# The first gate step in seven parts between the last attention steps, its weights loaded early

## The chip, the cores and the metric

The program runs on the 8 cores of one Trainium2 chip, each core with its own share of the work and no exchange between them. The metric is the device time of the slowest core in microseconds; before the change it is 2017.37 us (median of 3 runs, 2015.87 to 2022.57).

## The reference, cut to what matters

One layer: a projection of x gives q, k, v of a sliding-window attention A (16 query heads, 2 key/value heads, sinks) and of three dilated attentions B0, B1, B2 (8 query heads, 4 key/value heads), plus gates.

```python
ya = oa.reshape(n, l, A_WIDTH) * jax.nn.silu(za)
yb = ob.reshape(n, l, B_WIDTH) * jax.nn.silu(zb)
m = jax.nn.sigmoid(ga) * (ya @ w_br_a) + jax.nn.sigmoid(gb) * (yb @ w_br_b)
h = (DN_ALPHA * x + m @ w_out).astype(jnp.float32)
mu = jnp.mean(h, axis=-1, keepdims=True)
var = jnp.mean(jnp.square(h - mu), axis=-1, keepdims=True)
return ((h - mu) * lax.rsqrt(var + LN_EPS) * ln_g + ln_b).astype(x.dtype)
```

Here `ga`, `gb` are two further slices of x @ w_in, 2048 columns each. The sample group attends in addition to caches of the past.

## The kernel before, in words

Each core has 2048 prompt rows and 128 sample rows (17 tiles of 128 rows), and works in three stages.

**Attention.** The groups B2, B1, B0, A go one after the other, tile by tile. `make_plan` writes the order out by hand: the projection is cut into *pieces* (P, and for the SiLU gates Z or Z2, one step of 16 or 32 matmuls each) that are numbered, and every other step is put at a piece number with a priority. All engines walk through this one list, each doing its part of a step. The steps near the change:
- Z2 (L598): a gate piece of a pair of tiles; ScalarE then makes a sigmoid of it with three functions (L775, L778, L780), VectorE multiplies (L940, `zTA`) and so frees the bank `p_acc`.
- T (L624): transposes of a tile's k (one matmul) or q (four) into the single bank `p_tr`. VectorE copies k out (L946, `kT`), ScalarE q (L816, `qT`); only then may the next T start.
- QK, PV: one *block* of attention. TensorE makes the scores in `p_st` (L633), ScalarE the exponentials (L834, `PT`), VectorE masks them (L954), TensorE multiplies with v and with ones (L654, `p_ot`, `p_den`). `p_st` is single: a QK waits for the exponentials of the block before (`exped`).
- FIN, FINL, FINY: two blocks are one *unit* (half a tile's heads). VectorE adds up the denominator and copies the numerator out (L1038, L1039), which frees `p_ot` and `p_den` for the next unit (`fin_dve`); ScalarE makes the reciprocal (L850, L852); VectorE multiplies (L1054) and applies the gate (L1065, into `accD`, the place of ya0, or into `ytile`, which SyncE stores into `ya_s`). `y_done` counts these gates.
- CL, CQ, CP: load of a sample's cache into `cbk` from POOL's queue (L1164), its scores, its values (`p_cu`).

**Gate stage.** 80 steps (c, n): 16 column chunks c by 5 groups n of 4, 3, 3, 4, 3 tiles. A step has 44 matmuls with the weights `wch[c % 2]`: 16 for `p_ga` (L707), 16 for `p_gb` (L712), 8 for `p_ma` (L723: four from `ya0`, which lies in `accD`, four from `ya1`, read back from `ya_s`), 4 for `p_mb` (L728, from `yb`, which lies in `accN`). ScalarE takes two sigmoids, VectorE two products, POOL the sum. Step 0 uses the four banks p_acc0, p_acc1, p_tr, p_cu, and step 1 the banks of p_st, p_ot and p_den. `p_ga` and `p_gb` of step 0 are the four G0 steps (L610), already placed among the last attention steps. Its `p_ma` and `p_mb` stand at the start of `pe_output`, behind a wait for all gates of the attention (`y_done >= n_y`).

**Output stage.** `p_o` (L747), residual, LayerNorm, store.

`wch[0]` lies over memory that the attention uses for `qf`, `kvf` and `rt`, so it is loaded (L1247) after all tiles are packed and all key/value stores have landed.

Of the kernel before, what the change touches and what calls it, by code (L numbers as in the profile page):

```python
# [72 lines left out]
def make_plan():  # L73
# [76 lines left out]
    for t in tiles:  # L150
# [21 lines left out]
        last_full.append(t)  # L172
        i = max(i, cur)
# [7 lines left out]
        for hf in range(2 if g["isA"] else 1):  # L181
# [21 lines left out]
            cur = i + 4  # L203
# [77 lines left out]
    for h in range(4):  # L281
        put(len(pieces) + 1 + h, -1, op="G0", h=h, t=tiles[-1])
# [18 lines left out]
def build_program():  # L301
# [49 lines left out]
    with top:  # L351
# [168 lines left out]
        samp_tile = plan["samp"]  # L520

# [37 lines left out]
        def pe_attention(e):  # L559
            for st in steps:  # L560
# [1024 lines left out]
```

## Time and profile before

| | |
|---|---|
| median of 3 runs | 2017.37 us |
| the profiled execution | 2012.15 us, span 2010.6 us (core 6) |
| spans of the 8 cores | 1990.0 to 2010.6 us |
| PE busy | 1888.7 us, 94% of the span |
| DVE, ACT, POOL busy | 829.1, 541.1, 553.5 us |
| chain that ended last | PE 80%, DMA 9%, issue 3%, ACT 3% |
| attention stage / gate stage / output stage, core 6 | to 1111.9 us / 1116.7 to about 1764 us / to the end |

PE is TensorE's matmul work, PEld its weight loads, DVE VectorE, ACT ScalarE, POOL GpSimd, SP SyncE. A bracket behind a row of the timeline is the idle time of that engine just before it, and what ended it. PEclk is the clock granted to TensorE as a share of 2.4 GHz. A matmul's duration reaches over the start of the next one, so that lengths on PE are best read from one start to the next.

### The profile page before, as it was taken

To read this page: it belongs to the slowest core of one execution; us is meant where nothing else is said; L and a number is where in the kernel's file an instruction comes from. 1 tells how busy PE (TensorE), PEld (TensorE's weight loads), DVE (VectorE), ACT (ScalarE), POOL (GpSimd) and SP (SyncE) were. 2 spreads that over 40 slices of the span, in tenths; PEclk is the share of its full clock that TensorE was granted. 3 is DMA by queue.
4 is the path that set the end of the run, shared out by engine and by line. 5 is a ranking of instruction groups with operands and counts; after the bars stand their busy time and mean duration, and the time that the engine had idled before them with its cause. 6 is when DMAs were issued, how large, how long until landed. Compare 5 with 4: busy or idle time off the path is not lost.

```text
span 2010.6 us, 34407 instructions; the slowest of 8 cores (1990.0 to 2010.6 us)
## 1 busy us (share of the span) xinstructions
PE 1888.7 (94%) x12005; PEld 986.8 (49%) x12150; DVE 829.1 (41%) x1388; ACT 541.1 (27%) x816; POOL 553.5 (28%) x1176
## 2 busy tenths in 40 slices
PE   5899999999989979899997899999999999999997
PEld 1344444445555545555553455555555554544443
DVE  0344445554445425566664211111111111139877
ACT  0333332223434425455555211111111111100000
POOL 3455565554433432222231111111111111100000
PEclk9999999999999989999998899999999999999999
DMA  9868799779885757776527266557655653596632
GB/s 165 141 118 155 123 169 170 130 131 188 169 168 121 145 108 169 166 187 170 149 56 251 75 165 157 136 146 186 171 144 144 163 150 78 106 266 213 237 115 84
DMA packets 77574, 305.93 MB, mean 152 GB/s; under 512 B 17632, under 2 KB 36960, under 8 KB 66656
## 3 DMA queue, kind: packets, MB, share of 16 engines
q0 software_dynamic: 30384, 124.57, 37.9%
q10 hardware_dynamic: 3584, 89.27, 15.2%
q1 hardware_dynamic: 43440, 89.89, 13.8%
q8 instruction: 102, 1.67, 0.4%
q14 instruction: 64, 0.52, 0.1%
HBM read 383.82 MB, written 131.60 MB: 256 GB/s over the span
## 4 chain that ended last, share of the span: by engine, by line
PE 80%; DMA 9%; issue 3%; ACT 3%; POOL 2%; DVE 2%; ACTq 0%; DVEq 0%; POOLq 0%; SPq 0%
PE p_acc L576 23%; PE p_o L747 12%; PE p_ga L707 11%; PE p_gb L712 11%; PE p_ma L723 6%; PE p_acc L598 5%; DMA cbk<-ck_b 4%; PE p_mb L728 3%; PE p_ot L654 2%; PE p_tr L624 2%; DMA xT<-xt 2%; PE p_den L654 1%; DMA wch<-wch 1%; PE p_st L638 1%; ACT biasKV L775 1%
## 5 line engine op out<-in xcount | busy, mean ns | idle before, releaser
L576 PE MATMUL p_acc<-w,xT 128*128 128x512 bf16 (+1 forms) x2709 | 625.3, 376 | 41.5 <-DMA w<-w_b2kv 16.5
L576 PEld LDWEIGHTS p_acc<-w,xT 128*128 128x128 bf16 x2800 | 258.6, 99 | 310.4 <-issue 85.8
L1086 DVE TENSOR_TENSOR tA<-p_ma,sa 128x384 f32<-128x384 f32 (+1 forms) x80 | 48.9, 611 | 545.6 <-PE p_ma L723 545.6
L707 PE MATMUL p_ga<-xg,wch 128*128 128x384 bf16 (+1 forms) x1264 | 246.4, 348 | 3.0 <-DMA wch<-wch 3.0
L712 PE MATMUL p_gb<-xg,wch 128*128 128x384 bf16 (+1 forms) x1264 | 244.8, 347 | 0.0
L747 PE MATMUL p_o<-wo,mT 128*128 128x512 bf16 x1066 | 233.7, 379 | 2.2 <-DVE tB L1089 1.1
L834 ACT ACTIVATE PT<-p_st 128x1024 bf16<-128x1024 f32 x165 | 168.0, 1018 | 180.9 <-PE p_st L638 119.0
L598 PE MATMUL p_acc<-xT,w 128*128 128x256 bf16 x1536 | 183.1, 275 | 0.0
L1227 POOL TENSOR_TENSOR mo<-tA,tB 128x384 bf16<-128x384 f32 (+1 forms) x64 | 68.0, 1062 | 416.5 <-DVE tB L1089 416.5
L707 PEld LDWEIGHTS p_ga<-xg,wch 128*128 128x128 bf16 x1264 | 124.0, 98 | 112.7 <-issue 5.6
L954 DVE TENSOR_TENSOR PT<-PT,maskt 128x1024 bf16<-128x1024 bf16 x165 | 124.4, 754 | 128.1 <-ACT PT L834 126.5
L712 PEld LDWEIGHTS p_gb<-xg,wch 128*128 128x128 bf16 x1264 | 123.7, 98 | 108.2
L747 PEld LDWEIGHTS p_o<-wo,mT 128*128 128x128 bf16 x1088 | 106.4, 98 | 129.4 <-issue 1.2
L598 PEld LDWEIGHTS p_acc<-xT,w 128*128 128x128 bf16 x1536 | 146.5, 98 | 26.9 <-issue 9.1
L870 ACT ACTIVATE sa<-p_ga,bfm_sb 128x384 f32<-128x384 f32 (+1 forms) x80 | 49.8, 623 | 362.0 <-PE p_ga L707 362.0
L1200 POOL TENSOR_TENSOR rt<-kvf,cs_sb 128x64 f32<-128x64 f32 (+1 forms) x90 | 28.5, 317 | 426.4 <-PE p_tr L624 391.5
L920 DVE TENSOR_TENSOR kvf<-p_acc,biasKV 128x512 f32<-128x512 f32 (+1 forms) x90 | 57.2, 636 | 122.2 <-PE p_acc L576 114.5
L874 ACT ACTIVATE sbg<-p_gb,bfm_sb 128x384 f32<-128x384 f32 (+1 forms) x80 | 49.8, 623 | 183.0 <-PE p_gb L712 183.0
L816 ACT ACTIVATE qT<-p_tr 128x512 bf16<-128x512 f32 x85 | 51.3, 603 | 157.8 <-PE p_tr L624 157.7
L654 PE MATMUL p_ot<-PT,vt 128*64 128x256 bf16 (+1 forms) x528 | 79.6, 317 | 7.7 <-DVE PT L954 4.1
L920 DVE TENSOR_TENSOR qf<-p_acc,biasQ 128x512 f32<-128x512 f32 x85 | 58.7, 690 | 47.1 <-PE p_acc L576 36.4
L654 PE MATMUL p_den<-PT,ones 128*64 128x256 bf16 (+1 forms) x528 | 76.0, 303 | 0.0
(121 smaller groups left out, 1973.2 us busy)
## 6 DMA issues: line engine op xcount, KB each, us to landing
sst_b<-cache_b ACTq DMA_DIRECT2D x64, 1020.0 KB, 7.8
xT<-xt POOLq DMA_DIRECT2D x73, 512.0 KB, 9.0
wch<-wch POOLq DMA_DIRECT2D x16, 1408.0 KB, 15.1
hs<-xo SPq DMA_DIRECT2D x17, 1024.0 KB, 8.5
cbk<-ck_b POOLq DMA_DIRECT2D x16, 1024.0 KB, 13.9
y<-hs SPq DMA_DIRECT2D x16, 1024.0 KB, 6.8
sst_b<-cache_b ACTq DMA_DIRECT2D x16, 1008.0 KB, 7.3
xs<-xT SPq DMA_DIRECT2D x17, 512.0 KB, 11.7
```

What stands on the lines that cost most here:

```text
L576: mm = e.matmul(p_acc[st["bank"]][:, 0:st["w"]], lhsT=xT[n % 4][:, k, :], rhs=wslot[st["slot"]][:, k, 0:st["w"]], start=(k == 0), stop=(k ...
L598: mm = e.matmul(p_acc[st["bank"]][:, j * 256:(j + 1) * 256], lhsT=wslot[st["slot"]][:, k, cw * 128:(cw + 1) * 128], rhs=xall[:, s0:s0 + 2, ...
L654: mm = e.matmul(ptile[64 * e2:64 * e2 + 64, cp * w:cp * w + w], lhsT=lhs, rhs=rhs, start=(st["b"] == 0 and cp == 0), stop=True, skip_group ...
L707: mm = e.matmul(pg[s][0][:, 0:nn], lhsT=w[:, k, :], rhs=x[:, :, k, :], start=(k == 0), stop=(k == 15))
L712: mm = e.matmul(pg[s][1][:, 0:nn], lhsT=w[:, 16 + k, :], rhs=x[:, :, k, :], start=(k == 0), stop=(k == 15))
L723: mm = e.matmul(pg[s][2][:, 0:nn], lhsT=w[:, 32 + k, :], rhs=y, start=(k == 0), stop=(k == 7))
L728: mm = e.matmul(pg[s][3][:, 0:nn], lhsT=w[:, 40 + k, :], rhs=yb[:, k, n0:n0 + nn], start=(k == 0), stop=(k == 3))
L747: mm = e.matmul(po[b][:], lhsT=mT[n % 2][:, k, tl * 128:(tl + 1) * 128], rhs=wo[cg][:, k, :], start=(k == 0), stop=(k == 15))
L834: e.activation(out=PT[st["u"] % 2][:], in_=p_st[:], func=AF.Exp, scale=SCALE).then_inc(exped, 1)
L920: e.tensor_tensor(out=dst, in0=p_acc[st["bank"]][:, 0:st["w"]], in1=bias, op=ALU.add).then_inc(acc_free[st["bank"]], 1)
L954: e.tensor_tensor(out=pt, in0=pt, in1=m, op=ALU.mult).then_inc(masked, 1)
L1227: e.tensor_tensor(out=mo[r % 3][:, 0:nn] if n else mT[0][:, c, :], in0=tA[s][:, 0:nn], in1=tB[s][:, 0:nn], op=ALU.add).then_inc(m_rdy, 1)
```

## The change

- `wch[0]` lies where `zTB`, `zTsB`, `sampNB`, `sampDB` (B0's z and samples) and the first quarter of `cbk` lay. A's cache units, of 256 columns each, stand by twos in the last two quarters of `cbk`. `wch[1]`, `hs[2..7]` and `mT[0]` move too.
- The load of `wch[0]` is a step WG of POOL at piece `a0 + 112`, behind a wait for B0's samples.
- G0 is seven steps, one after each of the last places: 0 and 1 are `p_ga`, 2 and 3 `p_gb`, 4 and 5 `p_ma`, 6 `p_mb`. Each waits only for its own bank and data. Step 0 of the gate stage is left out of `pe_output`.
- Step 1 of the gate stage waits for the last exponentials (`exped`), in front of its `p_ma` for the last copy (`fin_dve`). The wait for all gates of the attention stands at step 3.
- The last tiles' T, QK and PV steps are moved one place earlier (`i -= 2`, `tr_at`, `cur = i + 3`).
- ScalarE's first sigmoid of the gate stage waits for the last cache scores and no longer for `y_done`.

```diff
@@ make_plan
+        if t is tiles[-1]:
+            i -= 2
         if t["full_two_before"]:
             i = max(i, t["full_two_before"]["qk_end"] + 1)
...
         last_full.append(t)
+        if t in tiles[-2:]:
+            i = t["tr_at"][1] + 2
         i = max(i, cur)
...
-            cur = i + 4
+            cur = i + (3 if t is tiles[-1] or t is tiles[-2] and hf else 4)
...
+        if nm == "A":
+            return (s % 4, 2 + s % 4 / 2, 2 + s % 4 / 2 + 0.5)
...
-    for h in range(4):
-        put(len(pieces) + 1 + h, -1, op="G0", h=h, t=tiles[-1])
+    for h in range(7):
+        put(len(pieces) + h, 2.7, op="G0", h=h, t=tiles[-1])
+    put(a0 + 112, 8, op="WG", t=tiles[-1])
@@ pe_attention, G0
+                    h, n0, nn = st["h"], *gate_groups[0]
+                    if h == 0:
                         e.wait_ge(wch_in[0], 16)
                         e.wait_ge(xg_in[0], 16 * tiles_of[0][1])
                         e.wait_ge(acc_free[0], plan["use"][0])
+                    elif h == 2:
                         e.wait_ge(acc_free[1], plan["use"][1])
+                    elif h == 4:
+                        e.wait_ge(tr_free, plan["count"]["tr"])
+                        e.wait_ge(y_done, G["A"]["tiles"][2 + 9]["units"][0]["y"])
+                    elif h == 5:
+                        e.wait_ge(ya1_in[0], 16)
+                    elif h == 6:
+                        e.wait_ge(c_fin, C_A)
...
@@ pe_output
-                if it == 0:
-                    e.wait_ge(tr_free, plan["count"]["tr"])
-                    e.wait_ge(c_fin, C_A)
+                if it == 1:
+                    e.wait_ge(exped, plan["count"]["u"])
...
                 if it == 1:
                     e.wait_ge(fin_dve, units[-1]["fd"])
+                if it == 3:
                     e.wait_ge(y_done, n_y)
                     e.wait_ge(ya1_in[1], 16)
@@ act_output
                 if it == 0:
-                    e.wait_ge(y_done, n_y)
+                    e.wait_ge(cq_done, C_A)
@@ pool_attention, pool_program
+                elif op == "WG":
+                    e.wait_ge(y_done, b0_sfin["y"])
+                    e.dma_start(out=wch[0][:], in_=wch_d[0].rearrange("p (k n) -> p k n", k=44)).then_inc(wch_in[0], 16)
...
-            e.dma_start(out=wch[0][:], in_=wch_d[0].rearrange("p (k n) -> p k n", k=44)).then_inc(wch_in[0], 16)
             e.wait_ge(y_done, n_y)
             e.dma_start(out=wch[1][:], in_=wch_d[1].rearrange("p (k n) -> p k n", k=44)).then_inc(wch_in[1], 16)
```

The next two fences show TensorE's order from the last but one Z2 step on, before the change. Columns: the line, the operation, output <- inputs, shape, count. A PV is four rows, `p_ot`, `p_den`, `p_ot`, `p_den`.

```order
L598 MATMUL p_acc<-xT,w_55 128x256 x16
L633 MATMUL p_st<-qT_92,kT 128x512 x2
L624 MATMUL p_tr<-maskt,qkb 128x128 x4
L654 MATMUL p_ot<-PT_88,vt 64x512
L654 MATMUL p_den<-PT_88,ones 64x512
L654 MATMUL p_ot<-PT_88,vt 64x512
L654 MATMUL p_den<-PT_88,ones 64x512
L610 MATMUL p_ga<-xg_59,wch_106 128x512 x8
L633 MATMUL p_st<-qT_92,kT 128x512 x2
L624 MATMUL p_tr<-maskt,qkb 128x128 x4
L610 MATMUL p_ga<-xg_59,wch_106 128x512 x8
```

The same place after the change, from the last Z2 step (the upper L611 here) to the first matmuls of the gate (L633).

```order
L611 MATMUL p_acc<-xT,w_55 128x256 x16
L666 MATMUL p_st<-qT_92,kT 128x512 x2
L657 MATMUL p_tr<-maskt,qkb 128x128 x4
L687 MATMUL p_ot<-PT_89,vt 64x512
L687 MATMUL p_den<-PT_89,ones 64x512
L687 MATMUL p_ot<-PT_89,vt 64x512
L687 MATMUL p_den<-PT_89,ones 64x512
L666 MATMUL p_st<-qT_93,kT 128x512 x2
L633 MATMUL p_ga<-xg_59,wch_109 128x512 x16
```

A further PV and a further QK now stand ahead of `p_ga`: 6 PVs are left behind the last Z2 step in place of 7, and `p_ga` comes in one run of 16.

The end of the attention on TensorE, before: from the last QK to step 1 of the gate stage (L707).

```order
L633 MATMUL p_st<-qT_93,kT 128x512 x2
L654 MATMUL p_ot<-PT_89,vt 64x512
L654 MATMUL p_den<-PT_89,ones 64x512
L654 MATMUL p_ot<-PT_89,vt 64x512
L654 MATMUL p_den<-PT_89,ones 64x512
L654 MATMUL p_ot<-PT_88,vt 64x512
L654 MATMUL p_den<-PT_88,ones 64x512
L654 MATMUL p_ot<-PT_88,vt 64x512
L654 MATMUL p_den<-PT_88,ones 64x512
L723 MATMUL p_ma<-accD,wch_106 128x512 x4
L723 MATMUL p_ma<-ya_108,wch_106 128x512 x4
L728 MATMUL p_mb<-accN,wch_106 128x512 x4
```

The same place after, from the last QK on; the row ahead of it is `p_ma` from `accD`, one PV earlier still.

```order
L666 MATMUL p_st<-qT_93,kT 128x512 x2
L639 MATMUL p_ma<-ya_106,wch_109 128x512 x4
L687 MATMUL p_ot<-PT_89,vt 64x512
L687 MATMUL p_den<-PT_89,ones 64x512
L687 MATMUL p_ot<-PT_89,vt 64x512
L687 MATMUL p_den<-PT_89,ones 64x512
L644 MATMUL p_mb<-accN,wch_109 128x512 x4
L687 MATMUL p_ot<-PT_88,vt 64x512
L687 MATMUL p_den<-PT_88,ones 64x512
L687 MATMUL p_ot<-PT_88,vt 64x512
L687 MATMUL p_den<-PT_88,ones 64x512
L737 MATMUL p_ga<-xg_60,wch_109 128x384 x16
```

`p_ma` and `p_mb` of step 0 stand between the last PVs, and step 1 follows the last PV at once.

VectorE around the last tile's k, before and after:

```order
L1054 TENSOR_TENSOR nsum<-nsum,dsum 128x512
L1065 TENSOR_TENSOR ytile_74<-nsum,zTA 128x512
L954 TENSOR_TENSOR PT_89<-PT_89,maskt 128x1024
L940 SCALAR_TENSOR_TENSOR zTA<-p_acc,bfm_sb,biasKV_98 128x2x128 x2
L954 TENSOR_TENSOR PT_88<-PT_88,maskt 128x1024
L946 CAST kT<-p_tr 128x128
```

```order
L970 SCALAR_TENSOR_TENSOR zTA<-p_acc,bfm_sb,biasKV_98 128x2x128 x2
L1084 TENSOR_TENSOR nsum<-nsum,dsum 128x512
L1095 TENSOR_TENSOR ytile_74<-nsum,zTA 128x512
L984 TENSOR_TENSOR PT_88<-PT_88,maskt 128x1024
L976 CAST kT<-p_tr 128x128
L970 SCALAR_TENSOR_TENSOR zTA<-p_acc,bfm_sb,biasKV_98 128x2x128 x2
```

The copy `kT` keeps a gate product and a mask ahead of it; on TensorE the T of that tile's k, and the last T behind it, stand two Z2 steps earlier than before.

## Rows read from the trace of the kernel before

**Rows 1.** The span of each core and its mean granted clock.

```profile
core 6: 2010.6 us, clock 0.981
core 7: 1990.3 us, clock 0.987
```

**Rows 2.** PE timeline, core 6: start us, us, operation, [idle before <-releaser].

```profile
1080.04 0.39 PE L654 MATMUL p_den<-PT,ones 128*64 128x512 bf16 x2
1088.76 3.57 PE L610 MATMUL p_ga<-xg,wch 128*128 128x512 bf16 x8 [8.33 <-DMA wch<-wch]
...
1092.95 1.89 PE L610 MATMUL p_ga<-xg,wch 128*128 128x512 bf16 x8
1094.77 0.41 PE L654 MATMUL p_ot<-PT,vt 128*64 128x512 bf16 x2
...
1095.33 1.90 PE L610 MATMUL p_gb<-xg,wch 128*128 128x512 bf16 x8
...
1101.67 0.41 PE L654 MATMUL p_ot<-PT,vt 128*64 128x512 bf16 x2 [1.41 <-DVE nsum L1039]
...
1103.32 0.61 PE L633 MATMUL p_st<-qT,kT 64*128 64x512 bf16 x2 [1.02 <-ACT PT L834]
1104.87 0.64 PE L654 MATMUL p_ot<-PT,vt 128*64 128x512 bf16 x2 [0.94 <-DVE PT L954]
...
1107.66 0.64 PE L654 MATMUL p_ot<-PT,vt 128*64 128x512 bf16 x2 [1.18 <-DVE nsum L1039]
...
1110.80 0.64 PE L654 MATMUL p_ot<-PT,vt 128*64 128x512 bf16 x2 [2.07 <-DVE PT L954]
...
1116.67 1.49 PE L723 MATMUL p_ma<-accD,wch 128*128 128x512 bf16 x3 [4.81 <-DVE ytile L1065]
...
1120.63 2.76 PE L707 MATMUL p_ga<-xg,wch 128*128 128x384 bf16 x16
```

**Rows 3.** Stretches: length, busy of PE, PEld, DVE, ACT, POOL; PEclk, DMA share, GB/s.

```profile
983.00:999.00 16.00, 13.53 (x113) 9.12 (x112) 8.37 (x21) 11.59 (x21) 1.27 (x4) 1.00 0.65 150
1080.00:1088.00 8.00, 0.42 (x4) 0.00 (x0) 4.12 (x7) 4.12 (x7) 0.00 (x0) 0.65 0.96 228
...
1104.00:1112.00 8.00, 3.75 (x14) 0.76 (x14) 4.69 (x8) 3.19 (x4) 0.00 (x0) 0.50 0.09 18
```

**Rows 4.** ACT timeline, core 6, around the last Z2 step.

```profile
1079.37 0.84 ACT L775 ACTIVATE biasKV<-p_acc,nbfm 128x256 f32<-128x256 f32 x2 [1.91 <-PE p_acc L598]
...
1081.56 1.00 ACT L834 ACTIVATE PT<-p_st 128x1024 bf16<-128x1024 f32 x1
```

**Rows 5.** DVE timeline, core 6, the same stretch and the last gate.

```profile
1073.30 0.88 DVE L940 SCALAR_TENSOR_TENSOR zTA<-p_acc,bfm_sb,biasKV 128x256 bf16<-128x256 f32 x2 [3.19 <-ACT biasKV L780]
...
1075.69 0.68 DVE L954 TENSOR_TENSOR PT<-PT,maskt 128x1024 bf16<-128x1024 bf16 x1
...
1078.17 0.28 DVE L946 CAST kT<-p_tr 128x128 bf16<-128x128 f32 x1
...
1115.35 0.69 DVE L1065 TENSOR_TENSOR ytile<-nsum,zTA 128x512 bf16<-128x512 f32 x1 [0.31 <-DVE nsum L1054]
```

**Rows 6.** POOL timeline, SP timeline: DMA issues near the change.

```profile
982.84 1.13 POOL L1164 DMA_DIRECT2D cbk<-ck_a  x2
...
1079.61 0.57 SPq L1297 DMA_DIRECT2D ya<-ya_s  x1
```

**Rows 7.** Chain of waits (start us, us to landing); DMA issues (KB, us to landing).

```profile
547.40 29.55 DMA cbk<-ck_b
...
1073.07 15.24 DMA wch<-wch
...
ya<-ya_s SPq DMA_DIRECT2D x1, 1536.0 KB, 14.6
```

**Rows 8.** PE timelines, core 6: a cache step, and a later wait.

```profile
1014.58 0.23 PE L670 MATMUL p_cu<-qbd,cbk 128*128 128x64 bf16 x2
...
1689.99 5.24 PE L707 MATMUL p_ga<-xg,wch 128*128 128x512 bf16 x16 [2.99 <-DMA wch<-wch]
```

More of the change, by code:

```diff
@@ L166, in make_plan @@
             t["tr"].append(st)
+            t["tr_at"].append(i)
             i += gap
@@ L428, in build_program @@
         mo = [sb(f"mo{i}", [128, 512], BF16, nxt()) for i in range(3)]
-        mT0_at = nxt()
-        mT = [sb("mT0", [128, 16, 512], BF16, mT0_at), sb("mT1", [128, 16, 512], BF16, R5 + 16384)]
-        hs = [sb(f"hs{i}", [128, DM], F32, R5 + 8192 * i if i < 2 else R6 + 8192 * i) for i in range(8)]
+        assert nxt() <= wch0_at
+        hs = [sb(f"hs{i}", [128, DM], F32, R5 + 8192 * i if i < 2 else hs_at + 8192 * (i - 2)) for i in range(8)]
+        assert BASE + nxt() <= 229344
         lng, lnb = sb("lng", [128, DM], F32, R6), sb("lnb", [128, DM], F32, R6 + 8192)
-        assert R6 + 8192 * 8 <= mT0_at and BASE + mT0_at + 16384 <= 229344
         with ExitStack() as s:
@@ L520, in build_program @@
         samp_tile = plan["samp"]
+        b0_sfin = next(st for st in steps if st["op"] == "SFIN" and st["t"] is samp_tile["B0"])
         bg_big = [("B2", s, 8 + 510 * k, 510) for s in range(NSAMP) for k in range(4)] + [("B1", s, 8, 504) for s in range(NSAMP)]
@@ L602, in pe_attention @@
                 elif op == "G0":
-                    which, half = divmod(st["h"], 2)
-                    if st["h"] == 0:
+                    h, n0, nn = st["h"], *gate_groups[0]
+                    if h == 0:
                         e.wait_ge(wch_in[0], 16)
@@ L607, in pe_attention @@
                         e.wait_ge(acc_free[0], plan["use"][0])
+                    elif h == 2:
                         e.wait_ge(acc_free[1], plan["use"][1])
-                    for k in range(8 * half, 8 * half + 8):
-                        mm = e.matmul(pg[0][which][:], lhsT=wch[0][:, 16 * which + k, :], rhs=xg[0][:, :, k, :], start=(k == 0), stop=(k == 15))
-                    if half:
-                        mm.then_inc(g_full[which][0], 1)
+                    elif h == 4:
[5 more added lines that the diff above has]
+                        e.wait_ge(c_fin, C_A)
+                    if h < 4:
+                        which, half = divmod(h, 2)
+                        for k in range(8 * half, 8 * half + 8):
+                            mm = e.matmul(pg[0][which][:], lhsT=wch[0][:, 16 * which + k, :], rhs=xg[0][:, :, k, :], start=(k == 0), stop=(k == 15))
+                        if half:
+                            mm.then_inc(g_full[which][0], 1)
+                    elif h < 6:
+                        for k in range(4 * (h - 4), 4 * (h - 4) + 4):
+                            y = ya0[:, k, n0:n0 + nn] if k < 4 else ya1[:, k - 4, n0:n0 + nn]
+                            mm = e.matmul(pg[0][2][:, 0:nn], lhsT=wch[0][:, 32 + k, :], rhs=y, start=(k == 0), stop=(k == 7))
+                        if h == 5:
+                            mm.then_inc(g_full[2][0], 1)
+                    else:
+                        for k in range(4):
+                            mm = e.matmul(pg[0][3][:, 0:nn], lhsT=wch[0][:, 40 + k, :], rhs=yb[:, k, n0:n0 + nn], start=(k == 0), stop=(k == 3))
+                        mm.then_inc(g_full[3][0], 1)
                 elif op == "T":
@@ L688, in pe_output @@
             for it, (c, n) in enumerate(gate_seq):
+                if it == 0:
+                    continue
                 n0, nn = gate_groups[n]
```

38 lines of the change are left out of this document (19 added, 19 removed).

## The prediction

> **What bounds the kernel now.** I read the spans of the cores first. The reader is to see two kinds of cores, 2010.6 us and 1990.3 us [rows 1]; the slower kind sets the metric, so every time below is core 6's. The page says that PE is busy for 94% and that the chain of waits is 80% PE. So the bound is TensorE, and a gain has to come out of TensorE's idle time or its low clock. The timeline of PE around the end of the attention shows where there is some [rows 2]: PE ends a PV at 1080.43 us and then stands for 8.33 us until `wch[0]` has landed. From 1101.67 us on six more waits follow: 1.41, 1.02, 0.94, 1.18, 2.07 and 4.81 us, and step 1 of the gate stage begins at 1120.63 us. The stretches tell the same: 0.42 of 8 us busy from 1080, 3.75 of 8 us from 1104 at half the clock [rows 3]. Last I followed both sides of it. Ahead of it, the load of `wch[0]` leaves at 1073.07 us and takes 15.24 us [rows 7]. Behind it the gate stage is one unbroken row of matmuls, so whatever step 1 gains in its start, the end gains too. The next wait for a DMA is the 2.99 us at 1689.99 us [rows 8]; that load is issued once TensorE has finished the step before, so it moves along with TensorE and gives nothing back.
>
> **The change part by part: what goes away.**
> (1) The wait for `wch[0]`: 8.33 us [rows 2]. The load is issued at about 984 us instead [rows 6], and with 15.24 us to landing [rows 7] it is there at about 1000 us, 80 us before its use.
> (2) The low clock behind that wait: the first 8 `p_ga` take 3.57 us, the next 8 take 1.89 us [rows 2]: 1.7 us.
> (3) The six waits of the tail: 1.41 + 1.02 + 0.94 + 1.18 + 2.07 + 4.81 = 11.4 us [rows 2]. They are there because behind `p_gb` TensorE has only attention left, and each block goes through ScalarE (1.00 us), VectorE (0.68 us) and, per unit, two further VectorE operations before the next PV. The change lays 20 of the 44 matmuls of step 0 (8 of `p_gb`, all `p_ma` and `p_mb`) into these gaps. The 4.81 us were for the last gate (`ytile`, ending at 1116.04 us [rows 5]); step 0 needs only older rows of y, and step 1 doesn't wait for it either.
> (4) The low clock of the tail: three PVs start 1104.87, 1107.66, 1110.80 us with `p_ot` at 0.64 us against 0.41 us, and a full PV is 1.00 us against 0.56 us (1094.77 to 1095.33): 1.3 us. Two QKs at 0.61 against 0.39: 0.4 us. The 12 matmuls from 1116.67 to 1120.63 us take 3.96 us; at the pace of 1092.95 to 1094.77 us (8 in 1.82 us) they would take 2.7: 1.3 us. Together 3.0 us [rows 2].
> Sum of what goes: 8.3 + 1.7 + 11.4 + 3.0 = 24.4 us. PE work itself stays the same: 44 matmuls of step 0, the same Z2, QK and PV.
>
> **What comes.** I laid the new order out by hand from the first moved QK (1065.3 us) on, with the durations of rows 2, 4 and 5. Three waits appear:
> (a) The two T of the last tile stand two Z2 steps earlier, and the bank `p_tr` is single. The k transposes run at about 1070.4 us, and on VectorE the copy `kT` stands behind a `zTA` pair (0.88), a product, a gate and a mask (about 0.65 each from start to start) [rows 5]. The `zTA` can't start before ScalarE's sigmoid of that pair, about 1074.0 us; so `kT` ends at 1077.3 us (before: 1078.45). The q transposes would be reached at 1075.5 us: 1.8 us of waiting. From both sides: 0 if VectorE is ahead of my layout by that much, 3 us if the sigmoid comes a further exponential (1.00 us) later.
> (b) Behind the last Z2 step (ends at 1081.8 us in the layout; before, ScalarE began on it at 1079.37) ScalarE needs 2.2 us from the sigmoid's first to the exponentials' start (1079.37 to 1081.56), and 1.00 us for those [rows 4]. The QK now in front of `p_ga` waits for them until 1085.3 us, while TensorE has finished its PV at 1082.9: 2.4 us. Before, `p_ga` stood in front of that QK and would have covered it. Bounds: 1.4 to 3.4 us, one exponential either way.
> (c) One PV of the last units waits 0.4 us for the copy of the unit before; the others find 4 or 8 gate matmuls in front of them (0.9 or 1.8 us), enough for the mask. Bounds 0 and the 1.18 us that the like wait takes now [rows 2].
> Sum of what comes: 4.6 us, bounds 1.4 and 7.6. Net: 24.4 - 4.6 = 19.8 us, and the hand layout itself has step 1 at 1100.0 us against 1120.63, 20.6 us. I take 20.2 us ahead of the clock.
> (d) The clock. Of waits with a known sequel, the one of 2.99 us left 16 matmuls at 5.24 us [rows 8] where others take 3.6, 1.6 us lost; in the tail the clock was at half from 1103.32 us on, after waits of 1.41 and 1.02 us with little work between [rows 2]. The new wait of 2.4 us has dense work on both sides. I charge half of 1.6 us: 0.8 us. Bounds: 0, and 12 us (all 44 gate matmuls and six PVs at the half clock, 44 x 0.22 + 6 x 0.44).
>
> Edits at no cost, and what hides them. The load of `wch[0]` at 984 us falls into a stretch where the DMA engines are 65% busy at 150 GB/s and PE at full clock waits for no DMA [rows 3]; one load of a cache unit stands behind it in POOL's queue, for a step at 1014.58 us [rows 8], some 30 us later. POOL's wait for B0's samples is over by then, since all of B0 lies far ahead of it. That ScalarE's first sigmoid no longer waits for the last gate costs nothing either; it stands behind the last reciprocal in its own queue. `ya1` is the one to watch: issued at 1079.61 us [rows 6], it takes 14.6 us [rows 7], beside the `wch[0]` load that is gone afterwards. In the new order it goes out at about 1082.3 us and is needed at about 1096.5 us: with the full 14.6 us it would be 0.4 us late, with less company on the queues it is early. The second part of `ya1` is now for step 3, whose `p_ma` comes 21 us behind the start of step 1. The last gate ends 4.2 us behind the last PV (1111.86 to 1116.04) [rows 2, 5], the store some 2 us later, and with the 14.6 us of the first, larger part it would be there after 21 us: just in time, and earlier with fewer bytes. ScalarE's, VectorE's and POOL's part of step 0 starts some 5 us after step 1 now, and step 2 needs its first result after 7 us.
>
> **The sum.** 20.2 - 0.8 = 19.4 us off. The profiled execution has 2012.15 us, which lies 5.2 us under the median of the runs and 3.7 us under the fastest of the three: 2012.15 - 19.4 = 1992.8 us for an execution like it, 2017.37 - 19.4 = 1998.0 us for the median. Cores such as 7 have a smaller wait, but they are 20 us ahead and stay off the metric.
>
> **The rivals.**
> *The clock stays at half through the new tail.* The trace has this in the old tail: 0.50 granted from 1104 to 1112 us [rows 3], with 3.75 of 8 us busy. Against it: the new one has PE about 85% busy in the layout, and from 1092.95 us on the clock was full again after 8 dense matmuls. Price 12 us, of which the waits (b) and (c) swallow some 2 as they shrink: gain 9.5, time 2007.9 us. The Trainium skill ("TensorE: Matmul & The Clock Gate", section "A second HAM failure mode: psum-queue depth-cycling") has this as a rule: short idle times between groups of matmuls, coming often enough, make the clock swing between its two levels. By that rule the interleaving could defeat itself; the granted 0.50 from 1104 to 1112 us agrees with it, and whether the new tail is dense enough no row of before shows.
> *`ya1` comes late.* Then TensorE stops in the middle of step 0, with a PV and a QK queued behind. For: 14.6 us to landing is just the room there is. Against: a competing load is gone. If it takes 18.3 us, about 4 us: 2002 us.
> *Nothing to be measured.* The gain would have to be given back where the gate stage depends on a load: `wch[1]` or the second `ya1`, both after the last gate. `wch[1]` has 30 us of room, `ya1` 4 us; for a gain under 6 us it would have to land 18 us later than now. 2011 to 2020 us.
> *Slower.* The early `wch[0]` load blocks what is queued behind it at 984 us, the cache unit for 1014.58 us. Loads of cache units did take 29.55 us [rows 7], in stretches with full DMA engines; that is just on time. It costs from a landing of 30 us on, and makes the kernel slower by over 6 us only beyond 56 us (30 + 20 + 6); at 60 us: 2021 to 2024 us. No row of this stretch is near.
>
> **How the numbers follow.** Forecast 0.68 (its own range 1994 to 2001.5 us); half clock 0.15; `ya1` late 0.09; nothing measurable 0.05; slower 0.03. The range: below, all of 24.4 us and the lower bound of what comes, with a little spread of the medians: 1991.5 us. Above it takes in the late `ya1` and the cases with the clock at half for a part of the tail, up to a gain of 11.5 us: 2006 us. What is left out above is most of the full half-clock case and the last two. A median of this kernel can be told from no change beyond 0.3%, 6 us: faster 0.92, same 0.05, slower 0.03.
>
> **What would show it.** In the changed kernel's trace: `p_ga` of step 0 with no wait for `wch`; a wait of about 1.8 us ahead of the last four transposes, released by `kT`; one of about 2.4 us ahead of the QK before `p_ga`, released by the exponentials; no wait over 0.5 us between there and step 1; step 1 some 35 us behind the QK that now comes first (1065.3 us), that is 20 us earlier than now against the rest of the program; granted clock near 1 throughout. A wait for `ya1` ahead of the second half of `p_ma`, matmuls of 0.43 us in `p_ga`, or waits for cache units after 984 us would prove me wrong.

## The result: 1.0% faster, 20.2 us by the first ratio

After the change the kernel takes 1999.03 us (median of 4 runs, the fastest 1997.32 us), the kernel before on the same chip 2019.97 us (4 runs). One run of each, 2268.44 and 2239.9 us, was disturbed and is left out of the ratio, as such runs are in every ratio below; without them the medians are 1998.10 and 2017.37 us. The ratio is 0.99, interval 0.9871 to 0.993: 20.2 us off by the ratio. A second measurement of the same two kernels on another chip gave 0.9922 (0.9903 to 0.9941), 15.7 us off. The forecast was 19.4 us off and 1998.0 us. The profiled executions differ by less: 2010.6 us of span [rows 1] against 1998.4 us.

The spans of the same two cores, after:

```profile
core 6: 1998.4 us, clock 0.985
core 7: 1978.7 us, clock 0.989
```

The busy time of PE from the page before, then from the page after:

```profile
PE 1888.7 (94%) x12005; PEld 986.8 (49%) x12150; DVE 829.1 (41%) x1388; ACT 541.1 (27%) x816; POOL 553.5 (28%) x1176
```

```profile
PE 1895.6 (95%) x12150; PEld 985.5 (49%) x12150; DVE 828.7 (41%) x1388; ACT 540.5 (27%) x816; POOL 553.9 (28%) x1176
```

PE's busy time is 7 us longer than before, but the two can't be compared so closely: the page before lists 12005 matmuls beside 12150 weight loads, the page after 12150 of both, so 145 matmul records are missing from the trace of before. VectorE, ScalarE and POOL are within 1 us of what they were. What changed is where TensorE stands. The PE timeline after, core 6, start us, us, operation, [idle before <-releaser]; it answers to [rows 2] (the first row is the first of the last Z2 steps):

```profile
1065.18 1.91 PE L611 MATMUL p_acc<-xT,w 128*128 128x256 bf16 x16
...
1076.42 0.22 PE L657 MATMUL p_tr<-maskt,qkb 128*128 128x128 bf16 x1 [1.79 <-POOL vt L1218]
...
1081.61 0.38 PE L657 MATMUL p_tr<-maskt,qkb 128*128 128x128 bf16 x4 [0.43 <-DVE kT L976]
...
1086.97 0.39 PE L687 MATMUL p_den<-PT,ones 128*64 128x512 bf16 x2
1090.27 0.61 PE L666 MATMUL p_st<-qT,kT 64*128 64x512 bf16 x2 [2.91 <-ACT PT L864]
1090.82 4.90 PE L633 MATMUL p_ga<-xg,wch 128*128 128x512 bf16 x16
...
1096.53 1.90 PE L633 MATMUL p_gb<-xg,wch 128*128 128x512 bf16 x8
...
1102.81 1.04 PE L639 MATMUL p_ma<-ya,wch 128*128 128x512 bf16 x4
1104.29 0.41 PE L687 MATMUL p_ot<-PT,vt 128*64 128x512 bf16 x2 [0.44 <-DVE nsum L1069]
...
1106.37 2.77 PE L737 MATMUL p_ga<-xg,wch 128*128 128x384 bf16 x16
```

The reader is to see: no wait for `wch` ahead of `p_ga`, no wait for `ya`, and of the six waits of the old tail one of 0.44 us. Four waits are left, 1.79 + 0.43 + 2.91 + 0.44 = 5.6 us, where seven of 19.8 us stood (8.33 + 11.4). The stretches say the same, and they answer to [rows 3] (length, busy of PE, PEld, DVE, ACT, POOL; PEclk, DMA share, GB/s):

```profile
985.00:1010.00 25.00, 22.87 (x170) 13.51 (x168) 15.09 (x36) 14.79 (x25) 5.62 (x13) 1.00 1.06 201
...
1088.00:1096.00 8.00, 5.73 (x22) 2.10 (x22) 3.37 (x6) 3.54 (x5) 0.00 (x0) 0.79 0.99 373
1096.00:1104.00 8.00, 7.85 (x42) 2.68 (x38) 5.22 (x8) 4.16 (x6) 0.00 (x0) 1.00 0.85 299
```

From 985 to 1010 us, while the early load of `wch[0]` runs, PE is at the full clock and busy for 22.87 of 25 us. From 1096 us, in the new tail, PE is busy for 7.85 of 8 us at the full clock. The low clock is now in the stretch before, behind the 2.91 us.

**A measure on all eight cores.** A span also holds what the attention stage happened to wait for. In this execution core 6 stood 4.07 us later already at its first Z2 step (1065.18 us against 1061.11), ahead of all moved waits. The early load is not the cause: POOL issues a cache unit at 966.77 us before and at 970.95 us after, so the 4.2 us were there 17 us before the load went out. So below I take on each core, from its PE timeline, the distance from the first of the last Z2 steps to the start of step 1 ("section"), and to the start of step 2, which also holds a low clock left over for step 1.

| kernel | section, 8 cores, us | median to step 1 | median to step 2 | time against before |
|---|---|---|---|---|
| before | 55.28 to 61.93 | 58.95 | 66.10 | |
| after, first execution | 39.68 to 44.06 | 42.47 | 49.64 | 0.9900 (0.9871 to 0.9930) |
| after, second | 39.69 to 42.48 | 41.18 | 48.34 | 0.9922 (0.9903 to 0.9941) |

The section became 16.5 or 17.8 us shorter; on core 6 it is 59.52 against 41.19 us, 18.3 us. By the two ratios the time moved by 20.2 and 15.7 us. So the gain is in this section, and the rest of the program gives little back: from step 1 to the end core 6 needs 892.0 us (1106.37 to 1998.4) where it needed 890.0 (1120.63 to 2010.6). From step 1 to the end the middle of the eight cores needs 891.8 us, before 890.3 us. The later wait of [rows 8] is still there:

```profile
1675.38 3.61 PE L737 MATMUL p_ga<-xg,wch 128*128 128x512 bf16 x16 [2.63 <-DMA wch<-wch]
```

### The profile page after: what moved, and what is told of

It reads as the page before. It is cut to its first block, busy times and chain, and to the rows that moved or that the text cites. A ratio compares the mean times of both kernels' runs of the same rounds, so it can differ in the third digit from the quotient of the medians.

```text
span 1998.4 us, 34553 instructions; the slowest of 8 cores (1975.9 to 1998.4 us)
## 1 busy us (share of the span) xinstructions
PE 1895.6 (95%) x12150; PEld 985.5 (49%) x12150; DVE 828.7 (41%) x1388; ACT 540.5 (27%) x816; POOL 553.9 (28%) x1176
## 4 chain that ended last, share of the span: by engine, by line
PE 78%; DMA 11%; issue 3%; ACT 3%; POOL 3%; DVE 2%; ACTq 0%; DVEq 0%; POOLq 0%; SPq 0%
PE p_acc L589 23%; PE p_ga L737 11%; PE p_gb L742 11%; PE p_o L777 9%; PE p_ma L753 6%; PE p_acc L611 5%; DMA cbk<-ck_b 5%; PE p_mb L758 3%; PE p_ot L687 2%; PE p_tr L657 2%; DMA xT<-xt 1%; PE p_den L687 1%; DMA y<-hs 1%; PE p_st L671 1%; DMA w<-w_b2kv 1%
## 5 line engine op out<-in xcount | busy, mean ns | idle before, releaser
L589 PE MATMUL p_acc<-w,xT 128*128 128x512 bf16 (+1 forms) x2800 | 639.9, 375 | 30.4 <-DMA w<-w_b2kv 18.2
L611 PE MATMUL p_acc<-xT,w 128*128 128x256 bf16 x1536 | 183.4, 275 | 0.0
L611 PEld LDWEIGHTS p_acc<-xT,w 128*128 128x128 bf16 x1536 | 146.5, 98 | 27.1 <-issue 9.2
L657 PE MATMUL p_tr<-maskt,qkb 128*128 128x128 bf16 x502 | 57.7, 222 | 23.9 <-POOL vt L1218 22.6
```

What stands on the lines that cost most here:

```text
L589: mm = e.matmul(p_acc[st["bank"]][:, 0:st["w"]], lhsT=xT[n % 4][:, k, :], rhs=wslot[st["slot"]][:, k, 0:st["w"]], start=(k == 0), stop=(k ...
L611: mm = e.matmul(p_acc[st["bank"]][:, j * 256:(j + 1) * 256], lhsT=wslot[st["slot"]][:, k, cw * 128:(cw + 1) * 128], rhs=xall[:, s0:s0 + 2, ...
L657: mm = e.matmul(p_tr[:, j * 128:(j + 1) * 128], lhsT=qkb[:, c:c + 128], rhs=ident, start=True, stop=True)
```

## The experiments

Three sets of kernels, each set on one chip beside the kernel before (2014.59, 2019.86 and 2015.07 us there). Table of all of them, then one by one.

| kernel | time, us | ratio (interval) | median to step 1 | median to step 2 |
|---|---|---|---|---|
| e1, early load alone | 2008.83 | 0.9969 (0.9959 to 0.9980) | 52.26 | 59.41 |
| e2, change with late load | 1997.94 | 0.9923 (0.9904 to 0.9943) | 44.02 | 51.18 |
| e3, change without the moved T, QK, PV | 1995.47 | 0.9913 (0.9894 to 0.9933) | 40.82 | 49.88 |
| e4, change, step 1 behind the last gate | 2004.54 | 0.9957 (0.9944 to 0.9970) | 46.18 | 55.08 |
| e5, 12 `p_ga` ahead of the waiting QK | 1994.89 | 0.9884 (0.9869 to 0.9899) | 37.47 | 44.64 |
| e6, last k transpose one place later | 2003.41 | 0.9923 (0.9904 to 0.9941) | 42.57 | 49.73 |
| e7, e5 with last T one step later | 1993.29 | 0.9876 (0.9861 to 0.9891) | 36.33 | 43.49 |
| e8, e7 with `wch` behind the cache unit | 1990.27 | 0.9876 (0.9860 to 0.9893) | 36.33 | 43.50 |
| e9, change with a second early load | 2011.45, one run | none | 40.37 | 47.53 |

**e1: the early load alone.** The G0 steps, `pe_output` and the order are those of before; only the memory layout and the place of the load are the change's.

```diff
+    put(a0 + 112, 8, op="WG", t=tiles[-1])
...
+                elif op == "WG":
+                    e.wait_ge(y_done, b0_sfin["y"])
+                    e.dma_start(out=wch[0][:], in_=wch_d[0].rearrange("p (k n) -> p k n", k=44)).then_inc(wch_in[0], 16)
...
-            e.dma_start(out=wch[0][:], in_=wch_d[0].rearrange("p (k n) -> p k n", k=44)).then_inc(wch_in[0], 16)
```

> The kernel before with only the early load of wch[0] and its place in memory; TensorE's order is that of before, and p_ma and p_mb of step 0 stand behind the last gate. If the 8.33 us wait and the low clock behind it are worth what the sum says (8.3 + 1.7), and the rest of the tail stays: step 1 about 9.5 us earlier than before, 2019.97 - 9.5 = 2010.5 us, the waits of 1.4, 1.0, 0.9, 1.2, 2.1 and 4.8 us still there. If the 8.33 us hid waits for ScalarE and VectorE that now come to light, only 6 to 8 us.

Measured: 0.9969, 6.2 us off, and to step 2 6.7 us less. That is the second branch of the expectation. The wait for `wch` is gone from all cores, but another stands in its place. PE timeline of e1, core 3:

```profile
1085.06 3.22 PE L619 MATMUL p_ga<-xg,wch 128*128 128x512 bf16 x8 [2.42 <-DVE zTA L949]
...
1111.68 1.86 PE L732 MATMUL p_ma<-accD,wch 128*128 128x512 bf16 x4 [4.43 <-DVE ytile L1074]
```

`p_ga` writes into the bank of the last Z2 step and has to wait 2.42 us until VectorE has taken that out (`zTA`). That wait lay hidden under the 8.33 us. All six waits of the tail are there too, the last at 4.43 us. So term (1) of the sum was not 8.33 us but some 6 of it (8.33 - 2.42), and (2), the clock behind it, stays on four cores: there the first 8 `p_ga` take 3.22 to 3.55 us, on the other four 1.89 us, the full clock [rows 2]. The last row also corrects a size: here all four `p_ma` are on record (x4) and the wait is 4.43 us. In [rows 2] only three are (x3), and the missing one lengthens the wait to 4.81 us.

**e2: the change with the load at its old place.**

```diff
-    put(a0 + 112, 8, op="WG", t=tiles[-1])
...
+            e.dma_start(out=wch[0][:], in_=wch_d[0].rearrange("p (k n) -> p k n", k=44)).then_inc(wch_in[0], 16)
```

> The changed kernel with wch[0] loaded where it was before (behind the last stores of keys and values), to its new place in memory. If the terms add up, the 10 us of (1) and (2) are lost: about 2009 us. My layout says otherwise: in the new order TensorE is held up ahead of p_ga until about 1090.8 us anyway, and the load would leave at about 1076.8 us and land at about 1092 us: 1.2 us of waiting and up to 1.5 us more at the low clock, so 1 to 3 us slower than the changed kernel, 2000 to 2002 us.

Measured: 0.9923, and 1.5 to 2.8 us more to step 2 than the change itself (51.18 against 49.64 and 48.34). PE timeline of e2, core 5:

```profile
1086.08 0.61 PE L665 MATMUL p_st<-qT,kT 64*128 64x512 bf16 x2 [2.90 <-ACT PT L863]
1089.60 6.49 PE L632 MATMUL p_ga<-xg,wch 128*128 128x512 bf16 x16 [2.91 <-DMA wch<-wch]
```

The wait for `wch` comes back on four cores of eight, with 2.28 to 3.36 us, and not with the 4.9 to 9.4 us of before, because the new order has a further PV, and a QK with its wait of 2.9 us, in front of `p_ga`. The two parts together give less than their sum: to step 2, e1 gives 6.7 us, e2 14.9 us, and both 16.5 or 17.8 us. Nearly all of the gain is the order of the steps; the early load adds 1.5 to 3 us to it. Whether the load is worth anything on the metric can't be told from these times: the intervals of e2 and of the change overlap.

**e3: the moved T, QK and PV put back.**

```diff
-        if t is tiles[-1]:
-            i -= 2
...
-        if t in tiles[-2:]:
-            i = t["tr_at"][1] + 2
...
-            cur = i + (3 if t is tiles[-1] or t is tiles[-2] and hf else 4)
+            cur = i + 4
```

> The changed kernel without the moves in the plan (T, QK and PV of the last tiles where they were before); early load and seven G0 parts stay. Laid out by hand: no wait for POOL's packing, p_ga split around a QK covers the exponentials, but the last two PVs have no gate matmuls ahead of them and wait about 1.7 and 2.4 us; step 1 about 1.3 us earlier than in the changed kernel, 1997 to 1999 us. The other theory, that the moves are what keeps TensorE fed at the end, says 3 to 5 us slower, 2002 to 2004 us.

Measured: 0.9913, the same as with the moves. PE timeline of e3, core 0:

```profile
1082.25 0.39 PE L662 MATMUL p_st<-qT,kT 64*128 64x512 bf16 x2 [0.45 <-ACT PT L860]
...
1094.74 0.41 PE L683 MATMUL p_ot<-PT,vt 128*64 128x512 bf16 x2 [0.83 <-DVE PT L980]
...
1097.34 0.41 PE L683 MATMUL p_ot<-PT,vt 128*64 128x512 bf16 x2 [1.65 <-DVE nsum L1065]
...
1100.47 0.64 PE L683 MATMUL p_ot<-PT,vt 128*64 128x512 bf16 x2 [2.51 <-DVE PT L980]
...
1101.47 4.76 PE L733 MATMUL p_ga<-xg,wch 128*128 128x384 bf16 x16
```

Without the moves the waits at `vt` and `kT` don't exist, and the 2.91 us ahead of the QK are 0.45 us. In their place the end of the tail waits: 0.83, 1.65 and 2.51 us, and the last of these leaves step 1 at 4.76 us where 2.77 is usual. The section alone (40.82 us on all cores) makes e3 look 1 us better; with step 1 it is level (49.88 against 49.64 and 48.34). The moves shift some 5 us of waiting (0.83 + 1.65 + 2.51) from the end to the Z2 steps and win nothing to be measured by it.

**e4: step 1 waits for the last gate, as step 0's `p_ma` did before.**

```diff
                     e.wait_ge(exped, plan["count"]["u"])
+                    e.wait_ge(y_done, n_y)
```

> The changed kernel with one wait put back: step 1 of the gate stage waits for the last gate of the attention. If the 4.81 us of the old tail were a cost of their own: step 1 at the end of ytile, 4.8 us later than in the changed kernel, and up to 1.5 us at the low clock behind it: 2004 to 2006 us. If something else holds step 1 by then (ScalarE's sigmoids, the second part of ya1), under 2 us.

PE timeline of e4, core 1:

```profile
1106.50 4.72 PE L738 MATMUL p_ga<-xg,wch 128*128 128x384 bf16 x16 [4.91 <-DVE ytile L1096]
```

The wait is there with 4.91 us on all cores, against 4.43 us before where no record is missing, and on this core the first 16 matmuls of step 1 lose a further 1.95 us to the clock (4.72 against 2.77). To step 2 it costs 5.4 to 6.7 us against the change, in the time 7 to 11.5 us (ratio 0.9957 against 0.9922 and 0.9900; on its own chip e4 is 9 us above e3). So the moved wait for the gates is one of the larger parts of the gain, 5 to 7 us, and the last wait in (3), with its clock in (4), holds.

**The change a second time,** as the base of the second set:

> The changed kernel once more, as the partner of the three kernels beside it on the same chip: about 1998 us, 0.991 of before.

Measured: 0.9922 (0.9903 to 0.9941) and 41.18 us. This interval and that of the first pair overlap from 0.9903 to 0.9930.

**e5: cover for the QK that waits.** `p_ga` is cut 12 and 4, and the 12 stand in front of the QK, where before the change 8 stood. Both halves of `p_gb` and the first half of `p_ma` move up by one or two places with it.

```diff
-    for h in range(7):
-        put(len(pieces) + h, 2.7, op="G0", h=h, t=tiles[-1])
+    for h, (at_, prio) in enumerate(((0, 1.5), (0, 2.7), (0, 2.8), (2, 2.7), (3, 2.7), (5, 2.7), (6, 2.7))):
+        put(len(pieces) + at_, prio, op="G0", h=h, t=tiles[-1])
...
-                        for k in range(8 * half, 8 * half + 8):
+                        cut = (0, 12 if which == 0 else 8, 16)
+                        for k in range(cut[half], cut[half + 1]):
```

> The changed kernel with 12 of the 16 p_ga of step 0 ahead of the QK that waits 2.91 us for the exponentials, and the first 8 p_gb right behind that QK; nothing else. If the wait is what my layout says (TensorE had nothing else to do): the wait falls to about 0.2 us, the low clock behind it (16 p_ga in 4.9 us) goes too, from the moved QK's stretch to step 1 about 38 us in place of 39.7 to 44, so 4 us faster than the changed kernel, about 1994 us. If ScalarE's chain sets the end of the attention, the waits come back at the later PVs and it is under 1.5 us.

PE timeline of e5, core 6:

```profile
1088.28 2.76 PE L634 MATMUL p_ga<-xg,wch 128*128 128x512 bf16 x12
...
1091.28 0.39 PE L667 MATMUL p_st<-qT,kT 64*128 64x512 bf16 x2 [0.23 <-ACT PT L865]
...
1101.58 0.41 PE L688 MATMUL p_ot<-PT,vt 128*64 128x512 bf16 x2 [0.81 <-DVE nsum L1070]
```

The 2.91 us became 0.23 us and 12 `p_ga` take 2.76 us, the full clock. To step 2 it is 44.64 us: 3.7 us less than the second execution of the change, 5.0 us less than the first. That is the wait (2.7 us) and the low clock behind it (up to 2.7 us), less 0.4 us at the last `nsum`. So the 2.9 us were the exponentials' chain without work to cover it, and the low clock hung on them. In the time the ratio is 0.9884 (0.9869 to 0.9899), clear of the change's 0.9903 to 0.9941 on the same chip.

**e6: the k transpose of the last tile one place later, out of the way of `vt`.**

```diff
-            st = put(i, 4, op="T", t=t, j0=j0, use=count["tr"])
+            st = put(i + (t is tiles[-1] and j0 is None), 4, op="T", t=t, j0=j0, use=count["tr"])
```

> The changed kernel with the transpose of the last tile's k one Z2 step later, nothing else. If the 1.79 us wait for POOL's packing is a loss of its own, it goes: 1.8 us faster, about 1996 us. If VectorE's copy of k (behind a gate pair that waits for ScalarE) is the real bound: the same 2.2 us now stand ahead of the q transposes, released by kT, and the time is that of the changed kernel.

PE timeline of e6, core 6:

```profile
1065.60 1.91 PE L611 MATMUL p_acc<-xT,w 128*128 128x256 bf16 x16
...
1082.04 0.38 PE L657 MATMUL p_tr<-maskt,qkb 128*128 128x128 bf16 x4 [2.15 <-DVE kT L976]
...
1091.84 0.39 PE L666 MATMUL p_st<-qT,kT 64*128 64x512 bf16 x2 [2.48 <-ACT PT L864]
1092.18 5.30 PE L633 MATMUL p_ga<-xg,wch 128*128 128x512 bf16 x16
```

The wait of 1.79 us for POOL is gone and comes back as 2.15 us for `kT` (0.43 before): no gain, 42.57 us. The last four transposes start 16.44 us after the first Z2 step (1082.04 - 1065.60), in the change 16.43 us (1081.61 - 1065.18). So VectorE's copy of k sets this place, and the wait for POOL cost nothing of its own: it stood in front of a wait that would have been there anyway.

**e7: e5 with both T of the last tile one step later.**

```diff
         if t is tiles[-1]:
-            i -= 2
+            i -= 1
```

> e5 with the transposes of the last tile one place later each (i -= 1 in place of i -= 2). Laid out by hand: no wait for the packing, none for kT, 0.1 us and 0.5 us for exponentials, 0.1 us for a copy; step 1 about 6 us earlier than in the changed kernel, 35 to 36 us after the start of the Z2 steps (39.7 to 44 there, 40.8 without the moves): about 1992 us. If the layout overlooks a wait: between that and e5.

PE timeline of e7, core 3:

```profile
1083.49 2.76 PE L634 MATMUL p_ga<-xg,wch 128*128 128x512 bf16 x12
...
1087.25 0.39 PE L667 MATMUL p_st<-qT,kT 64*128 64x512 bf16 x2 [0.99 <-ACT PT L865]
...
1099.86 2.77 PE L738 MATMUL p_ga<-xg,wch 128*128 128x384 bf16 x16
```

Both waits of the T are gone, one of 0.99 us comes in at the QK. The section is 36.3 us on every core. The ratio 0.9876 (0.9861 to 0.9891) lies outside the change's own of the same chip (0.9903 to 0.9941): this version beats both kernels, by 9 us and by 25 us.

**e8: e7 with the load of `wch[0]` behind the next cache unit in POOL's queue.**

```diff
-    put(a0 + 112, 8, op="WG", t=tiles[-1])
+    put(a0 + 118, 8, op="WG", t=tiles[-1])
```

> e7 with the load of wch[0] put behind both cache units in POOL's queue and no longer between them. In the changed kernel the unit behind the load took 27.4 us to land on the slowest core, in e7 16 to 27 us, with some 30 us of room. If the queue order is the reason, the unit lands in under 6 us again; the x tiles of SyncE's queue, which took 23.7 us, stay slow, since they only share the DMA engines. The time is that of e7, about 1993 us, as nobody waited for the unit.

Measured: 0.9876 (0.9860 to 0.9893), the same as e7. The landing of the cache units did change. Loads of `cbk` from 960 to 1110 us, e7 on core 5, then e8 on core 6 (the longest of each kernel):

```profile
DMA to landing us min/median/max: 2.3/5.3/27.8
```

```profile
DMA to landing us min/median/max: 2.3/5.7/9.0
```

In e7 the longest takes 26.7 to 27.8 us on four cores and 16 us on the others, in e8 at most 9.0 us on any core. As it had room in either case, the time is the same.

**e9: the change with a second load of the same size behind `wch[0]`,** 1408 KB into a tensor in DRAM that nothing reads. This kernel does that copy in addition to the work, and `p_ga` of step 0 waits for both.

```diff
+                    e.dma_start(out=spare_d, in_=wch_d[1]).then_inc(wch_in[0], 16)
```

> The changed kernel with the load at that place doubled: a second one of the same size and kind, of other weights, into a scratch tensor in DRAM right behind the first, ahead of the cache unit in the same queue. If what is queued behind the load has to wait for it, the unit lands 15 to 22 us later than its 22 to 27 us, past its 30 us of room, and TensorE stands 7 to 19 us at the cache scores near 1018 us, on some of the cores at least: the rival by which the change would have been slower, 2005 to 2018 us. If the DMA engines share themselves out over the queue's transfers, the unit is late by less than 5 us and no wait shows.

PE timeline of e9, core 4:

```profile
1031.50 0.26 PE L704 MATMUL p_cu<-qbd,cbk 128*128 128x64 bf16 x2 [16.38 <-DMA cbk<-ck_a]
```

The cache unit now takes 39 to 46 us to land, and TensorE stands for 9.2 to 16.4 us on all eight cores. The section itself is as in the change. The one run takes 2011.45 us (its kernel before: 2015.07), so most of the gain is gone. So the slower rival's mechanism exists, and its point is where the prediction put it: the longest landing less the wait is 30.0 us on core 4 (46.4 - 16.4) and on core 6 (39.2 - 9.2). The change itself stays 3 us on the good side of it, as the next section shows.

## Why the prediction held, and which steps of it did not

**(1) and (2), the wait for `wch` and its clock: 8.3 + 1.7 us.** The wait is gone. As a price of the early load they were too large: e1 shows 6.2 us for both, where the sum has 10.0, because a wait of 2.42 us for the bank stood under the one for `wch`, and on four cores the low clock stayed. In the whole change the wait for the bank doesn't show, since wait (b), at the same place and longer, was charged.

**(3) and (4), the tail: 11.4 + 3.0 us.** The 4.81 us in (3) hold 0.38 us of a matmul that is missing from the trace (4.43 us on cores that show all four); that belongs to (4), and the sum of the two stays. All but 0.44 us of the waits is gone, and from 1096 us the clock is full. The order of the steps alone (e2) is worth 14.9 us to step 2.

**(a), 1.8 us at `kT`: the chain is as told, 2.2 us in all, but one wait in front of it was overlooked.** The wait at `kT` is 0.43 us. Ahead of it stands one that the layout didn't have, 1.79 us at the k transpose itself, released by POOL, which packs the tile (`vt`). I moved the T two steps ahead and followed only VectorE and ScalarE. The rows of POOL and VectorE after, core 6:

```profile
1075.88 0.29 POOL L1218 CAST vt<-kvf 128x128 bf16<-128x128 f32 x1
```

```profile
1078.19 0.88 DVE L970 SCALAR_TENSOR_TENSOR zTA<-p_acc,bfm_sb,biasKV 128x256 bf16<-128x256 f32 x2 [3.19 <-ACT biasKV L810]
...
1081.18 0.28 DVE L976 CAST kT<-p_tr 128x128 bf16<-128x128 f32 x1
```

The packing ends at 1076.17 us, the transpose starts at 1076.42 us. That delay hides most of the wait on VectorE that I did see. e6 tells which of the two counts: without the wait for POOL the last transposes start at the same place. The layout had the copy `kT` end 16.2 us after the first Z2 step (1077.3 - 1061.11), and it ends after 16.3 us (1081.46 - 1065.18). So the mechanism of (a) was right; the step missed ahead of it, POOL's packing, cost nothing here.

**(b), 2.4 us ahead of the QK: 2.91 us** (3.2 on two cores), within its bounds of 1.4 to 3.4. ScalarE after, core 6:

```profile
1086.95 0.82 ACT L805 ACTIVATE biasKV<-p_acc,nbfm 128x256 f32<-128x256 f32 x2
...
1089.12 1.00 ACT L864 ACTIVATE PT<-p_st 128x1024 bf16<-128x1024 f32 x1
```

From the sigmoid's start to the exponentials' start are 2.17 us (2.2 in the working [rows 4]), then 1.00 us: the chain is as told.

**(c), 0.4 us at the copy: 0.44 us.** That PV has four `p_ma` in front of it. The other four behind `p_ga`, with 4 to 16 gate matmuls in front, wait for nothing.

**(d), the clock, 0.8 us: by core 0 to 2.7 us.** On core 6 the 16 `p_ga` take 4.90 us, 1.3 us over the 3.62 us of core 2, and the QK in front of it 0.2 us more. Over the eight cores the 16 `p_ga` are 1.9 us over 3.62 on average, in the second execution 1.4 us. So the term was about half of what it should have been: the step that failed is to charge half of the row of 2.99 us, because dense work stands on both sides. The whole row's 1.6 us was the better price, and one row could not tell how much it differs from core to core (last section). The row itself shows that: after the change the same wait is 2.63 us, and its 16 `p_ga` take 3.61 us, the full clock.

**The sum on core 6.** 24.4 - (1.79 + 0.43 + 2.91 + 0.44) - 1.5 = 17.3 us; measured 18.3 us. By parts the prediction had 19.8 - 0.8 = 19.0 us, and 19.4 us after a mean with the hand layout. The waits came out 1.0 us longer than its 4.6 us (those of (a) by 0.4, (b) by 0.5), the clock cost 0.7 us more. Of the 1.0 us between 17.3 and 18.3, 0.7 us are two small waits of the old section that the sum left out, this one and one of 0.25 us behind it. Before, core 6:

```profile
1061.11 1.91 PE L598 MATMUL p_acc<-xT,w 128*128 128x256 bf16 x16
...
1074.18 0.39 PE L633 MATMUL p_st<-qT,kT 64*128 64x512 bf16 x2 [0.45 <-ACT PT L834]
```

So the waits were priced 1.0 us too low and the clock 0.7 us, and 0.7 us the other way cancels a part. That 19.4 lies within 1 us of the first ratio's 20.2 us is luck; the second gave 15.7 us, and the two hold 17, 18 and 19.4 alike.

**The loads, where the working was thin.** The landing of `wch[0]` was taken as 15.24 us from one row and the cache unit behind it as free. DMA issues after, core 6, from 984 to 1000 us (KB, us to landing):

```profile
wch<-wch POOLq DMA_DIRECT2D x1, 1408.0 KB, 22.5
xT<-xs SPq DMA_DIRECT2D x2, 512.0 KB, 23.7
```

POOL's issues of the two, and the use of the unit on PE:

```profile
987.61 0.54 POOL L1192 DMA_DIRECT2D wch<-wch  x1
988.13 0.55 POOL L1197 DMA_DIRECT2D cbk<-ck_a  x1
```

```profile
1018.65 0.23 PE L703 MATMUL p_cu<-qbd,cbk 128*128 128x64 bf16 x2
```

All the loads of cache units from 960 to 1110 us on this core:

```profile
DMA to landing us min/median/max: 2.4/4.6/27.4
```

The unit behind `wch` was issued at 988.13 us and took 27.4 us; it was needed at 1018.65 us, 30.5 us later. "No row of this stretch is near" was true of the rows before, where the longest such landing on this core is 5.0 us, and misled: the load itself changed the stretch. 3 us were left, and e9 shows what lies beyond. To TensorE the early load cost nothing in the change: from 960 us to the first Z2 step no wait of it is released by a DMA, on any core. The room of some 30 us was right, the expected landing was not. `ya1`, the one that I watched, took 7.4 us and not 14.6, with this row to answer to [rows 7]:

```profile
ya<-ya_s SPq DMA_DIRECT2D x1, 1536.0 KB, 7.4
```

**The rivals.** The half clock through the new tail fell: 1.00 from 1096 us on. (Its price was also counted a little high: 12 us on top of the 0.8 us of (d), which is the same clock.) The rule beside it, in the Trainium skill ("TensorE: Matmul & The Clock Gate", section "A second HAM failure mode: psum-queue depth-cycling"), that short idle times between groups of matmuls, coming often enough, make the clock swing, is not borne out by the new tail: idle times of 0.2 to 1.0 us (0.44 here, those of e5 and e7) left the clock full. It fell behind single longer ones, the 2.9 us here, the 2.51 us of e3 and the 4.91 us of e4. `ya1` late fell, nothing to be measured fell, and slower is near but did not come. The prediction's price of slower has a slip: by its own rule, cost from a landing of 30 us on, 60 us would give 2028 us (1998.0 + 30) and not 2021 to 2024.

## What to carry to other kernels

When a step is moved earlier, lay out every engine that feeds it, the one that seems idle too, and then ask which of the waits ends last: taking away the one for POOL alone (e6) won nothing, because VectorE's stood behind it. The moves of T, QK and PV were worth nothing in this change (e3), although the order as a whole was worth 15 us. Work that is put between attention steps should stand in front of the step that waits, not behind it: 12 matmuls moved over one QK gave 3.7 to 5.0 us, because a wait of 3 us that is covered also takes its low clock along. A large background load is to be priced by what stands behind it in its queue and by the loads of other queues beside it, and issuing the small one first cost nothing here (e8).

## What the runs showed of the hardware that I had not expected

**The clock behind one and the same wait.** In the one execution of the changed kernel, the wait ahead of the QK is 2.91 us on cores 1, 2, 4, 5, 6 and 7 within 0.01 us. The 16 `p_ga` behind it take 3.62 us on core 2, 4.90 on core 6, 4.96 on core 7, 6.19 on cores 1 and 4, 6.27 us on core 5. Of the wait of 1.79 us (1.78 to 1.79 on all cores) six cores lost no clock: the 16 `p_acc` behind it take 1.91 us there, and 3.53 and 3.25 us on cores 0 and 3. PE timelines, core 2, then core 5:

```profile
1088.08 0.39 PE L666 MATMUL p_st<-qT,kT 64*128 64x512 bf16 x2 [2.91 <-ACT PT L864]
1088.41 3.62 PE L633 MATMUL p_ga<-xg,wch 128*128 128x512 bf16 x16
```

```profile
1086.38 0.61 PE L666 MATMUL p_st<-qT,kT 64*128 64x512 bf16 x2 [2.92 <-ACT PT L864]
1086.92 6.27 PE L633 MATMUL p_ga<-xg,wch 128*128 128x512 bf16 x16
```

A stretch at the lower of the two levels (1.2 GHz) begins on one core and doesn't on another, with the same idle time and the same work. So the section of this kernel has a spread of 2.7 us from this wait alone, and that of e7 and e8, without it, is 36.3 us on every core. It is not so with every such wait: in e6, behind 2.48 us, the 16 `p_ga` take 5.28 to 5.30 us on all eight cores. What decides it stays open.

**One load slows loads of other queues.** The two xT loads of SP's queue beside `wch[0]` took 23.7 us on core 6, where they took 6.4 us before. e2 is the test: the changed order without the early load has them at 4.7 to 7.0 us and every cache unit at 6.4 us or less, on all cores. The slowing follows the load: in e8, with the order in POOL's queue changed, they take 19.1 to 26.8 us on four cores; in e9, beside two such loads, 41.3 us (core 4). The cache unit took 27.4 us behind `wch[0]` and, in e8 on core 6, at most 9.0 us ahead of it. The Trainium skill ("DMA: Bandwidth & Descriptors", section "Queues, rings and completion order") has each pair of queue row and engine as a ring of its own, between which an engine takes turns by packets. The unit lies in the same queue as the load, and there the order decides (27.4 against 9.0 us); the xT loads lie in another, and taking turns still leaves them at nearly four times their time. `wch[0]` itself took 22.5 us on core 6 and 15.1 to 26.9 us over the cores, where before it took 12.4 to 16.5 us.
